# Weight pieces read as two rows of 4 KB for each partition

### What does this kernel compute?

```python
h = rmsnorm(x, attn_norm[l])
proj = h @ w_in[l]
q, kv, nsa_g, z, xbc, dt, merge_g = split_columns(proj, IN_SIZES)
o_nsa = native_sparse_attention(q, kv, nsa_g, ...)
o_ssm = mamba2_mixer(z, xbc, dt, ...)
g = jax.nn.sigmoid(merge_g.reshape(B, S, 2, D) + gate_bias[l])
merged = g[:, :, 0] * (o_nsa @ w_branch_nsa[l]) + g[:, :, 1] * (o_ssm @ w_branch_ssm[l])
x = x + merged @ w_out[l]
x = x + peer_ffn(rmsnorm(x, ffn_norm[l]), peer_w_q[l], peer_sub_keys[l], peer_u[l], peer_v[l])
```

### What was edited?

On the host each weight kind except `small` is laid out so that a piece is two blocks, each of 128 rows of 1024 float32 (4 KB); the first block holds the left halves of the 128 rows, the second the right halves. The transfer of a piece reads, for each partition, one row of each block, and writes them side by side, so that the slot of the ring holds the same as before. The number of transfers, their size, order and waits are unchanged.

```diff
+HALVES = 2
...
-                width = KT * SMALL if kind == "small" else PIECE
-                sp.dma_start(slot_ap(n, width), a[kind][i]).then_inc(landed[n % SLOTS], 16)
+                if kind == "small":
+                    into, rows = slot_ap(n, KT * SMALL), a[kind][i]
+                else:
+                    into = slot_ap(n).rearrange("p (h c) -> p h c", h=HALVES)
+                    rows = a[kind][i].rearrange("h p c -> p h c")
+                sp.dma_start(into, rows).then_inc(landed[n % SLOTS], 16)
...
+def in_halves(pieces):
+
+    return pieces.reshape(-1, P, HALVES, PIECE // HALVES).transpose(0, 2, 1, 3)
...
+    shared.update({n: in_halves(shared[n]) for n in AT_KINDS if n != "small"})
```

### What did one profiled run look like?

How to read it: one execution, slowest core, us unless ns; L and a number is a source line. 1 busy time by engine, 2 the same in 40 slices (tenths; PEclk the granted TensorE clock), 3 DMA queues, 4 the chain that set the end, 5 groups by cost and what they waited for, 6 DMA issues and landing times.

```text
span 779.5 us, 11276 instructions; the slowest of 8 cores (775.9 to 779.5 us)
## 1 busy us (share of the span) xinstructions
PE 589.1 (76%) x4732; PEld 378.2 (49%) x4732; DVE 362.8 (47%) x645; ACT 254.0 (33%) x444; POOL 97.9 (13%) x84
## 2 busy tenths in 40 slices
PE   4799999998999999999888655666662565544355
PEld 3687878865668887877763200002221243221112
DVE  4835481535547564754441100001158788655641
ACT  4523231341425634322332000000212598644420
POOL 1200000000000000000000000000044377433230
PEclk9899999999999999999997765555666657655555
DMA  8999999999999999999999999999999999999994
GB/s 265 341 343 338 327 347 337 343 332 331 346 342 345 318 341 340 343 330 329 337 343 343 324 345 340 345 338 335 341 339 339 338 330 342 335 335 335 337 343 153
DMA packets 36689, 258.32 MB, mean 331 GB/s; under 512 B 4563, under 2 KB 4567, under 8 KB 5763
## 3 DMA queue, kind: packets, MB, share of 16 engines
q1 hardware_dynamic: 26784, 191.77, 72.7%
q0 software_dynamic: 9664, 65.30, 24.7%
q10 hardware_dynamic: 192, 0.55, 0.3%
HBM read 260.25 MB, written 0.26 MB: 334 GB/s over the span
## 4 chain that ended last, share of the span: by engine, by line
DMA 48%; PE 38%; DVE 7%; ACT 4%; issue 3%; POOL 1%; SPq 0%; DVEq 0%; POOLq 0%
PE bank L376 21%; DMA ring_sb<-peer_v,v_rows_sb 11%; PE bank L417 7%; DMA ring_sb<-w_wo 7%; DMA ring_sb<-w_v 6%; DMA ring_sb<-w_x 5%; DMA ring_sb<-w_wqb 4%; DMA ring_sb<-w_bn 3%; DMA ring_sb<-w_wqa 3%; DMA ring_sb<-w_bs 3%; PE bank L393 3%; DMA ring_sb<-w_wink 2%; DMA ring_sb<-peer_v,expert_sb 2%; DVE ring_sb L1660 2%; ACT w_hi_sb L903 1%
## 5 line engine op out<-in xcount | busy, mean ns | idle before, releaser
L1209 DVE TENSOR_TENSOR ring_lo_sb<-ring_sb,w_hi_sb 128x2048 fp32r<-128x2048 f32 x44 | 100.8, 2291 | 171.4 <-ACT w_hi_sb L903 171.1
L903 ACT ACTIVATE w_hi_sb<-ring_sb 128x2048 fp32r<-128x2048 f32 x44 | 84.1, 1912 | 195.1 <-DMA ring_sb<-w_x 83.2
L799 PE MATMUL bank<-ring_sb,g_row_sb 128*32 128x256 f32 x496 | 55.2, 590 | 91.1 <-DMA ring_sb<-peer_v,v_rows_sb 62.2
L417 PE MATMUL bank<-ring_sb,late_sb 128*32 128x512 f32 (+1 forms) x512 | 81.1, 759 | 48.8 <-DMA ring_sb<-w_bs 16.9
L376 PEld LDWEIGHTS bank<-h_hi_sb,w_hi_sb 128*128 128x128 f32 x576 | 71.2, 191 | 36.3 <-issue 31.4
L376 PE MATMUL bank<-h_hi_sb,w_hi_sb 128*128 128x256 f32 x576 | 78.4, 289 | 8.1 <-ACT w_hi_sb L903 7.4
L1660 DVE CUSTOM_DVE_ANT_0 ring_sb<-ring_sb,kT_sb 128x2048 f32<-128x2048 f32 x32 | 73.1, 2286 | 9.7 <-DMA ring_sb<-peer_u,expert_sb 9.5
L376 PE MATMUL bank<-h_lo_sb,w_hi_sb 128*128 128x256 f32 x576 | 75.1, 284 | 0.0
L376 PE MATMUL bank<-h_hi_sb,ring_lo_sb 128*128 128x256 f32 x576 | 75.0, 283 | 0.0
L799 PEld LDWEIGHTS bank<-ring_sb,g_row_sb 128*32 128x32 f32 x496 | 17.6, 149 | 114.0 <-DMA ring_sb<-peer_v,v_rows_sb 70.3
L376 PEld LDWEIGHTS bank<-h_lo_sb,w_hi_sb 128*128 128x128 f32 x576 | 71.8, 193 | 0.0
(11 more groups left out here) (285 smaller groups left out, 633.1 us busy)
## 6 DMA issues: line engine op xcount, KB each, us to landing
ring_sb<-w_mg SPq DMA_DIRECT2D x32, 1024.0 KB, 16.8
ring_sb<-w_q SPq DMA_DIRECT2D x16, 1024.0 KB, 13.6
ring_sb<-w_z SPq DMA_DIRECT2D x16, 1024.0 KB, 19.0
ring_sb<-w_x SPq DMA_DIRECT2D x16, 1024.0 KB, 17.0
ring_sb<-w_bn SPq DMA_DIRECT2D x16, 1024.0 KB, 22.2
ring_sb<-w_bs SPq DMA_DIRECT2D x16, 1024.0 KB, 26.3
ring_sb<-w_wo SPq DMA_DIRECT2D x16, 1024.0 KB, 26.0
ring_sb<-w_v SPq DMA_DIRECT2D x8, 1024.0 KB, 22.6
```

The lines of the kernel that those rows point to most:

```text
L417: mm = pe.matmul(b[j * OWN:(j + 1) * OWN, 0:cols], lhs(kt), w[:, at:at + cols], start=(kt == 0), stop=(kt == KT - 1 and kind not in bias_r ...
L799: mm = pe.matmul(bank[h][j * OWN:(j + 1) * OWN, 0:S].rearrange("p (q c) -> p q c", q=2), pick_ap(e), by_block[:, h, j], start=False, stop= ...
L903: return act.activation(out, x, ACT.Copy)
L1209: v.tensor_tensor(lo_ap(n), slot_ap(n), hi_of(m).bitcast(F32), ALU.subtract).then_inc(lo_ready, 1)
```

### What were the times without the change?

| | us |
|---|---|
| time, median of 3 runs | 780.37 |
| lowest and highest | 779.89, 781.43 |
| the profiled execution: span of its slowest core | 779.5 |
| the profiled execution: spans of all cores | 775.9 to 779.5 |
| PE busy | 589.1 |
| DVE busy | 362.8 |
| ACT busy | 254.0 |
| POOL busy | 97.9 |

### What happened to the run time?

The edit cost 2.3% of the run time.

| | before | after |
|---|---|---|
| time, median, us | 780.13 | 798.52 |
| lowest and highest | 778.78, 781.43 | 797.92, 799.75 |
| ratio, 95% interval | | 1.0229 (1.0199 to 1.0258) |
| span of the slowest core in the profiled execution, us | 779.5 (core 2) | 796.2 (core 7) |
| PE, DVE, ACT, POOL busy, us | 589.1, 362.8, 254.0, 97.9 | 588.1, 363.7, 253.9, 97.3 |

The kernel became slower by 18.4 us. In some executions of a kernel the cores of one die show a lower clock and the time is some per cent longer; the ratios in this document leave such executions out, the medians don't. The engines do the same work for the same time; the difference lies in the transfers.

What follows compares the result with a forecast made beforehand. The prediction took transfers to bound the kernel almost everywhere. With packet cost hidden, a 1% better rate on the rewritten queue's 566 us saved 5.7 us from 780.13, giving 775 us, range 762 to 790.

Steps and rivals of the forecast that it cites:

- the transfers bound the kernel: Almost everywhere: DMA engines 99 to 100% busy in the three stretches shown, so time is bytes over rate, 258.32 MB.
- the cost of a packet is hidden: Rewritten weight queue: engines handle 8 KB packets faster than fed, memory limits, so about 1,490 more packets per engine cost nothing.
- slices of 377 and 381 GB/s: Weights-only stage: short slices 11% above the mean of 339 GB/s, taken to show that engines had room.
- reads from two blocks spread better, for 1% on the rate: Rewritten weight queue: alternating blocks 512 KB apart even out reads; 1% of 566 us, 5.7 us gained.
- The unhidden cost: Weight queue: if nothing hid a packet's cost, 5 ns each would give 7 us.
- the strongest way to the other side: Weight queue: engines limited by their packets, 4 KB at 330 GB/s, 15 us more, 795 us; slower given 0.30.
- the 186 full pieces and 1,490 packets: Weight queue: some 186 full pieces going from 128 to 256 packets, about 1,490 more packets on each engine.
- its 351 for a core: Weight queue: the skill's rate in GB/s for 4 KiB rows, by which the queue would save 19 us.

### Why was the prediction wrong?

Main cause: the smaller packets themselves. A weight piece moves in 256 packets of 4 KB instead of 128 of 8 KB, which costs about 12 us while weights have the DMA engines to themselves, and about 6 us more where the expert gathers, still in 8 KB packets, share the engines with the last weights. The kernel went from 780.13 to 798.52 us, ratio 1.0229; 775 us was forecast, with a range to 790.

- **That the transfers bound the kernel** was right. Compute times did not move, and the time followed the transfers.
- **That the cost of a packet is hidden** is the step that failed. The forecast took the 8 KB stream to be limited by the memory that eight cores read at once, with engines that had room, and offered as evidence slices of 377 and 381 GB/s over a mean of 339. Those slices were 2 us long. The changed kernel shows one of 377 as well, with a mean of 333. The row that counted was the DMA share of 1.00 at an even rate: a packet cost of 6 to 7 ns (an estimate from the rates) went straight into it. The rate fell on all cores, from 338 to 339 GB/s to 333 to 335 between 400 and 540 us. The first gather came 11.8 us later. When all but the last eight weight pieces were put back to 8 KB packets, it came 10.4 us earlier than with those pieces in 4 KB packets, on one chip. With 2 KB packets the rate fell to 319 GB/s and the kernel took 1.073 times as long as before.
- **That reads from two blocks spread better, for 1% on the rate**, was not borne out. 8 KB packets from two blocks ran at 0.9961 (0.9932 to 0.9991) of the time before, which leaves room for a small gain, but their rate between 400 and 540 us, 335 to 338 GB/s on the cores, was no higher than that of 8 KB packets from one block on the same chip (335 to 338); 4 KB packets from halves that lie side by side ran at 1.0243 of the time before, as slow as the change.
- **The unhidden cost was put at 5 ns a packet and 7 us, and in the strongest way to the other side at 330 GB/s and 15 us.** That rival had the right mechanism, and no term for the sharing below. Its rate of 330 was too low and its 15 us too much: over 20 to 540 us the rate was 332 instead of 338 to 339 GB/s, which is 7 to 8 ns a packet, and 1,376 packets more on each engine ahead of the last eight pieces make 10 to 11 us of the 11.8 measured. Two smaller slips changed little: the 186 full pieces and 1,490 packets are 180 and 1,440 by the packets of the trace, and the stretches cited move 338 to 339 GB/s, not 336 to 339.
- **What no term held** is the sharing of the engines. The gathers were said to keep their 8 KB rows, with no thought for what that does to the other queue. From the first gather on the weights moved at 84 GB/s instead of 140 (slowest cores), and the last piece, on which the choice of the second set of experts hangs, was used 21.2 us after that gather instead of 15.3 (medians of the cores). Over all kernels run, this took 15.3 to 16.9 us where the last eight pieces moved in 8 KB packets, 19.1 to 21.2 us with 4 KB and 34.7 us with 2 KB. The gathers, served sooner, gained nothing: on the slowest cores eight had been issued in both kernels when the last weight piece landed, 5.6 MB of them were then still on their way before the change and only 3.8 MB after it, and GpSimd could issue no more until VectorE had freed slots of the ring. So the engines were busy for 0.86 of the time instead of 0.99 in the 42 us up to the first gather of shared rows. With only the last eight pieces put back to 8 KB packets, the time was 1.0152 times that of before; with those eight alone in 4 KB packets it was 1.0070 times, 5.5 us for 8 MB. The two add up to 2.22% of the 2.29%.

The Trainium skill ("DMA: Bandwidth & Descriptors", section "Queues, rings and completion order") says that each DMA engine goes round the queues it has work for at the granularity of packets. The traces agree as to direction: in 4 us from about 4 us after the first gather, the weight queue moved 0.50 MB beside 0.93 MB of gathers before (medians of the cores), and 0.38 beside 0.97 after. By the count of the profile's packets that is 72 beside 120 and 98 beside 124, so the turns are not strictly one packet each in these records. In another set of runs, on one chip, such a window held 0.41 MB beside 0.96 with the last eight pieces in 8 KB packets, and 0.28 beside 1.18 with all in 4 KB. From one chip to another it tells less: with 8 KB packets from two blocks, in a third set of runs, it held only 0.23 beside 1.17. The times of the last piece, above, separate the packet sizes; the bytes in one such window don't.

The forecast also drew on the Trainium skill ("DMA: Bandwidth & Descriptors", section "iDMA fabric — 4 AXI ports for 8 engines, asymmetric across TPBs"): about 702 GB/s in total for two cores that each load with rows of 4 KiB, half of which is its 351 for a core. No run here came near: 4 KB rows gave 330 to 335 GB/s between 400 and 540 us, 8 KB rows 335 to 339.

Open: whether the few ns of a packet are spent in the engine or in the memory behind it, and whether the kernel with 8 KB packets from two blocks gained anything: the ratio says 0.4%, the medians 0.24%.

### What carries over to other kernels?

Where the DMA engines are busy for the whole of a stretch at an even rate, count packets beside bytes: here halving 8 KB rows cost 1.5 to 2% of the rate, quartering them 6%. Where two queues meet, ask which of them carries what the critical chain waits for; here the last weights took 2 to 6 us longer once their packets were smaller than those of the gathers, so it is worth giving the urgent stream packets at least as large as those of the one it meets. Don't read headroom out of short slices of a rate.

### What did the runs show of the hardware?

- One more packet takes 6 to 8 ns of an engine's time beyond its bytes, at 4 KB and at 2 KB, with eight cores reading at once: an estimate from 339 and 334 GB/s in the first runs, 338, 331 to 332 and 318 in a second set on one chip (medians of the cores, 400 to 540 us, packets of 8, 4 and 2 KB).
- Issuing a transfer of 256 packets from SyncE took 0.37 us in the median of the `w_x` pieces, which landed 19.3 us after their issue, and 2.9 us in that of the `w_wo` pieces, which landed 23.0 us after (as it seems, because the queue had no room); one of 128 packets took 0.33 us in the kernel before for both, and 0.53 us for both where its rows came from two blocks.
- Two fewer pieces on their way left the rate between 400 and 540 us at 338 GB/s, and lowered the engines' busy share from 20 to 60 us to 0.89; the whole kernel took 0.38% longer.
- The kernel before took 780.13, 785.09 and 793.11 us in three sets of runs, the last two on two different chips, a spread of 1.7%: only kernels timed beside each other can be compared at the size of this change.
